# Mean of squares from two fp32r halves, split queries and row sums by a ones column in a two-layer encoder kernel

**Trace summary.** One profiled execution on the slowest core, in us unless ns is written; L12 is line 12 of the kernel. 1 busy time (PEld: TensorE's weight loads), 2 busy tenths in 40 slices (PEclk: granted clock), 3 DMA queues, 4 the chain that ended last, 5 costly groups with the idle time before them and its releaser, 6 DMA issues.

```text
span 359.5 us, 6160 instructions; the slowest of 8 cores (358.0 to 359.5 us)
## 1 busy us (share of the span) xinstructions
PE 349.3 (97%) x2050; PEld 290.1 (81%) x2050; DVE 253.6 (71%) x485; ACT 203.0 (56%) x322; POOL 6.9 (2%) x16
## 2 busy tenths in 40 slices
PE   8999999999999999999999999999999989999993
PEld 8887888888888888888888988898787765587672
DVE  4599598868877786487478557887459546697553
ACT  4794778457446726542663447374364348676742
POOL 2100200000000000000000000000000010000000
PEclk9999999999999999999999999999999999999999
DMA  7996833211301411240132013122309999940001
GB/s 180 298 307 230 224 93 105 73 58 55 113 11 59 118 58 31 74 111 21 59 109 67 2 60 118 58 91 87 117 3 272 313 311 289 335 177 2 0 2 58
DMA packets 12174, 42.72 MB, mean 119 GB/s; under 512 B 1280, under 2 KB 1552, under 8 KB 12016
## 3 DMA queue, kind: packets, MB, share of 16 engines
q1 hardware_dynamic: 11248, 39.33, 35.1%
q0 software_dynamic: 752, 2.99, 3.3%
q10 hardware_dynamic: 144, 0.02, 0.0%
HBM read 41.81 MB, written 0.52 MB: 118 GB/s over the span
## 4 chain that ended last, share of the span: by engine, by line
PE 93%; DVE 3%; issue 2%; ACT 1%; DVEq 0%; POOL 0%; ACTq 0%; POOLq 0%
PE ps L470 16%; PE ps L472 15%; PE ps L471 15%; PE ps L578 9%; PE ps L494 7%; PE ps L527 4%; PE ps L764 4%; PE ps L495 3%; PE ps L544 2%; PE ps L569 2%; PE ps L517 2%; PE ps L481 2%; PE ps L800 1%; PE ps L554 1%; PE ps L852 1%
## 5 line engine op out<-in xcount | busy, mean ns | idle before, releaser
L470 PE MATMUL ps<-h,w_hi 128*128 128x512 f32 x208 | 83.3, 400 | 0.0
L472 PE MATMUL ps<-h,w_lo 128*128 128x512 f32 x208 | 81.3, 391 | 0.0
L471 PE MATMUL ps<-h,w_hi 128*128 128x512 f32 x208 | 81.0, 389 | 0.0
L472 PEld LDWEIGHTS ps<-h,w_lo 128*128 128x128 f32 x208 | 39.0, 188 | 8.4
L470 PEld LDWEIGHTS ps<-h,w_hi 128*128 128x128 f32 x208 | 39.1, 188 | 7.7
L471 PEld LDWEIGHTS ps<-h,w_hi 128*128 128x128 f32 x208 | 39.1, 188 | 7.4
L1284 DVE TENSOR_TENSOR w_lo<-raw,w_hi 128x1024 fp32r<-128x1024 f32 x33 | 39.7, 1220 | 2.5 <-ACT w_hi L939 2.3
L494 PE MATMUL ps<-h,w_hi 128*128 128x384 f32 x128 | 38.7, 369 | 0.2 <-issue 0.2
L939 ACT CAST w_hi<-raw 128x1024 fp32r<-128x1024 f32 x33 | 34.2, 1041 | 1.5 <-PE ps L472 1.5
L495 PE MATMUL ps<-h,w_lo 128*128 128x192 f32 x128 | 32.1, 251 | 0.0
L1384 DVE TENSOR_TENSOR fs<-ps,rstd 128x1024 f32<-128x1024 f32 x8 | 9.8, 1223 | 21.1 <-PE ps L472 17.3
(11 more groups left out here) (262 smaller groups left out, 650.3 us busy)
## 6 DMA issues: line engine op xcount, KB each, us to landing
raw<-weights SPq DMA_DIRECT2D x37, 512.0 KB, 3.8
w_q<-weights SPq DMA_DIRECT2D x4, 1024.0 KB, 11.3
x_raw<-x_t SPq DMA_DIRECT2D x6, 512.0 KB, 11.0
raw<-weights SPq DMA_DIRECT2D x1, 2048.0 KB, 10.9
w_gate_late<-weights SPq DMA_DIRECT2D x1, 2048.0 KB, 23.2
w_out<-weights SPq DMA_DIRECT2D x1, 2048.0 KB, 28.8
w_q<-weights SPq DMA_DIRECT2D x1, 2048.0 KB, 14.6
raw_early<-early_rows SPq DMA_DIRECT2D x3, 384.0 KB, 9.9
```

What stands on the lines that cost most here:

```text
L470: pe.matmul(dst, w[0], v[0], start=start, stop=False)
L471: pe.matmul(dst, w[0], v[1], start=False, stop=False)
L472: return pe.matmul(dst, w[1], v[0], start=False, stop=stop)
```

**Timings so far.**

| | before |
|---|---|
| time, median of 3 | 361.07 us (360.98 to 361.16) |
| the profiled execution: its time, span of its slowest core | 361.08 us, 359.5 us |
| spans of the 8 cores | 358.0 to 359.5 us |
| TensorE clock granted, mean of each core | 0.996 to 0.999 |
| PE busy | 349.3 us (97%) |
| PEld busy | 290.1 us (81%) |
| DVE busy | 253.6 us (71%) |
| ACT busy | 203.0 us (56%) |
| chain that ended last | PE 93%, DVE 3%, issue 2%, ACT 1% |

**Computes.**

```python
def rmsnorm(x, gain):
    return x * rsqrt(mean(x * x, axis=-1) + 1e-6) * gain

for layer in range(2):
    h = rmsnorm(x, norm_pre[layer])
    y = hgrn2_mixer(h, ...) if layer == 0 else swa_sink_mixer(h, ...)
    x = x + rmsnorm(y, norm_post[layer])

def swa_sink_mixer(h, w_in, sinks, w_out):        # 16 query heads, 2 key heads, 64 wide
    q, k, v, gate = split(h @ w_in)               # D = 1024
    logits = q @ band(k).T / 8 - alibi            # 64 queries against 128 keys
    m = max(logits.max(-1), sink)
    e = exp(logits - m)
    p = e / (e.sum(-1) + exp(sink - m))
    return ((p @ band(v)) * silu(gate)) @ w_out
```

**Patch.** The warm-up has 14 products where it had 17. The mean of `x`'s squares is taken from a high and a low part of the sum in fp32r (four products of 512 columns) behind the first block of the last row, where it was two plain fp32 products before the last passes of row 6. In layer B's query projection the rows 4 to 7 go in three passes with weights split at the end of layer A; rows 0 to 3 stay plain fp32. A column of ones beside the values gives the softmax's row sums from TensorE, where ScalarE accumulated them in the exponentials. `head_output`, `head_mean` and `halo_out(4)`, `halo_out(5)` change places with `own_out`, the loads of `w_q` and `w_out` and the splits of the weights come in another order, and in the softmax some VectorE work comes in another order. The core of the diff, with one line of context:

```diff
-WARM_UP_FIRST = 17
+WARM_UP_FIRST = 14
...
 LATE_SPLIT = [*range(BLK_G, BLK_OUT_B + 8)]
+QUERY_SPLIT = [*range(BLK_Q + 4, BLK_Q + 8)]
...
     w_gate_lo, w_out_lo = z("w_gate_lo", [P, 4, KB * P], F32R), z("w_out_lo", [P, 4, KB * P], F32R)
+    q_hi = sb("q_hi", [P, 4, KB * P], F32R, offset=w_at + 4 * KB * P * 4)
...
     fs = sb("fs", [P, 2, T])
+    sums_at = at[0]
     log_sig = sb("log_sig", [P, T])
     v_dim = sb("v_dim", [P, T])
+    acc_parts = sb("acc_parts", [P, 2, T], F32R, offset=sums_at)
     spare_at = at[0]
...
     scores = sb("scores", [P, LOC + 2 * CHUNK])
+    state_at = at[0]
     state = sb("state", [P, P])
+    ones_r = sb("ones_r", [P, P], F32R, offset=state_at)
     assert at[0] <= nc.sbuf_usable_end, (at[0], nc.sbuf_usable_end)
...
+    DV = DH + 1
+
     def value_ps(qd):
-        return ps[:, 2 + qd % 2, qd // 2 * 256:qd // 2 * 256 + PER_QUAD * DH]
+        return ps[:, (2, 3, 5, 7)[qd], 0:PER_QUAD * DV].rearrange("p (h d) -> p h d", d=DV)
+
+    def value_dims(qd):
+
+        return value_ps(qd)[:, :, 0:DH] if qd < 2 else value_ps(qd)[:, :, 1:DV]
+
+    def value_sums(pair):
+
+        c = DH if pair == 0 else 0
+        banks = ps[:, 2:4] if pair == 0 else ps[:, 5:8:2]
+        return banks[:, :, c:c + (PER_QUAD - 1) * DV + 1:DV]
...
         if n < BLK_OUT_B + 4:
-            return w_out[:, n - BLK_OUT_B]
-        return w_q[:, n - BLK_OUT_B - 4]
+            return w_q[:, n - BLK_OUT_B]
+        return w_out[:, n - BLK_OUT_B - 4]
...
+        if n < BLK_K:
+            return q_hi[:, QUERY_SPLIT.index(n)]
         if n < BLK_OUT_B:
...
+        if n < BLK_K:
+            return late_r[n - BLK_Q][:]
         if n < BLK_G + 4:
...
         if n < BLK_OUT_B + 4:
-            return w_out_lo[:, n - BLK_OUT_B]
-        return late_r[n - BLK_OUT_B - 4][:]
+            return late_r[n - BLK_OUT_B][:]
+        return w_out_lo[:, n - BLK_OUT_B - 4]
...
             return S.rows_lo, len(ROW_GROUPS)
+        if n in QUERY_SPLIT:
+            return S.w_lo_ready, BLK_Q - EARLY_BLOCKS + QUERY_SPLIT.index(n) + 1
         return S.w_lo_ready, n - EARLY_BLOCKS + 1
...
     x1_norm, v_b, kb, vb = neg_f, q_loc, qg_raw, qg_sig
+    vb_dims = vb[:, 0:2, 0:KV * DV].rearrange("p b (g d) -> p b g d", g=KV)[:, :, :, 0:DH]
     own = slice(CHUNK, LOC)
...
             sp.wait_ge(S.block_used, BLK_OUT_A)
-            for i in range(4):
+            for i in (2, 3, 0, 1):
                 load_late(i, w_q[:, 2 * i:2 * i + 2])
...
             load_late(6, w_gate_late[:])
-            load_late(7, w_out[:])
             sp.wait_ge(S.block_used, BLK_Q + 4)
-            load_late(8, w_q[:, 0:4])
+            load_late(7, w_q[:, 0:4])
+            sp.wait_ge(S.block_used, BLK_K)
+            load_late(8, w_out[:])
...
             def x_mean():
-                pe.wait_ge(S.x_summed, KB - 1)
-                for half in range(2):
-                    last = pe.matmul(ps[:, 6 + half, :], ones[:], acc[:, half * HALF:(half + 1) * HALF],
-                                     start=True, stop=True)
+                pe.wait_ge(S.x_lo, parts_of_x(KB - 1, 0) + 1)
+                for part_of_sum in range(2):
+                    for half, c in enumerate(TOKEN_HALVES):
+                        last = pe.matmul(ps[:, 6 + half, :], ones_r[:], acc_parts[:, part_of_sum, c],
+                                         start=part_of_sum == 0, stop=part_of_sum == 1)
                 last.then_inc(S.x_mean, 1)
...
                 for half, v_part, w_part in order:
-                    if k == KB - 2 and (half, w_part) == (0, 1):
-                        x_mean()
                     for n in range(EARLY_BLOCKS):
...
                 last.then_inc(S.block_used, 1)
+                if n == 0:
+                    x_mean()
             pe.wait_ge(S.consts_loaded, 16)
...
-            def own_out(k):
+            def own_out(k, halves=(0, 1)):
...
                 pe.wait_ge(S.mixed_lo_ready, k + 1)
-                for g in range(2):
+                for g in halves:
                     n = BLK_OUT_A + 2 * (k // 2) + g
...
             prefix_state(last_head)
-            own_out(4)
+            own_out(4, (0,))
             head_output(last_head)
+            own_out(4, (1,))
+            head_mean(last_head)
             own_out(5)
-            head_mean(last_head)
+            own_out(6)
             halo_out(4)
-            own_out(6)
+            own_out(7)
             halo_out(5)
-            own_out(7)
             halo_out(6)
...
                     n = BLK_Q + 2 * (k // 2) + g
-                    if k % 2 == 0 and g == 0:
-                        late_ready(n)
-                    last = pe.matmul(ps[:, 6 + g, :], h1[:, k, own], late_rows(n)[:, k % 2],
-                                     start=k == 0, stop=k == KB - 1)
+                    if n in QUERY_SPLIT:
+                        pe.wait_ge(S.h1_lo_ready, 1)
+                        pe.wait_ge(*low_ready(n))
+                        last = three_pass(ps[:, 6 + g, :], (h1_hi[:, k], h1_lo[:, k]), part(late_parts(n), ALL, k % 2),
+                                          False, k == KB - 1)
+                    else:
+                        if k % 2 == 0 and g == 0:
+                            late_ready(n)
+                        last = pe.matmul(ps[:, 6 + g, :], h1[:, k, own], late_rows(n)[:, k % 2],
+                                         start=k == 0, stop=False)
                     if k % 2:
...
                 else:
-                    pe.wait_ge(S.values_scaled, qd - 1)
+                    pe.wait_ge(S.probs_t_late, 2)
                 for i in range(PER_QUAD):
...
                     for c in range(2):
-                        last = pe.matmul(value_ps(qd)[c * CHUNK:(c + 1) * CHUNK, i * DH:(i + 1) * DH],
+                        last = pe.matmul(value_ps(qd)[c * CHUNK:(c + 1) * CHUNK, i],
                                          probs_t[:, head, c * CHUNK:(c + 1) * CHUNK],
-                                         vb[:, c, g * DH:(g + 1) * DH], start=True, stop=True)
+                                         vb[:, c, g * DH:g * DH + DV], start=True, stop=True)
                 last.then_inc(S.pv_done, 1)
...
             a.activation(log1mlb[:], lb_col[:], ACT.Ln, scale=-1.0, bias=one_col[:])
+            act.wait_ge(S.x_summed, KB - 1)
+            a.copy(acc_parts[:, 0], acc[:]).then_inc(S.x_hi, 1)
             act.wait_ge(S.x_mean, 1)
...
+
+            def query_high(n):
+                act.wait_ge(late_loaded[max(i for i, first in enumerate(LATE_GROUPS) if first <= n)], 16)
+                act.wait_ge(S.block_used, BLK_OUT_A + SPLIT_SLOTS)
+                a.copy(late_high(n), late_blocks(n)).then_inc(S.w_hi_ready, 1)
...
             high(BLK_OUT_A + 7)
+            query_high(BLK_Q + 4)
+            query_high(BLK_Q + 5)
             keep_state(hd)
+            query_high(BLK_Q + 6)
             square_output(hd)
...
             mixed_high(hd)
+            query_high(BLK_Q + 7)
...
             inverse_rms(own_rms[:], x1_ssq[:], 1.0 / D, S.rms_logged, S.own_rms_ready, 3)
+            act.wait_ge(S.h1_odd, KB // 2)
+            act.wait_ge(S.h1_even, KB // 2)
+            a.copy(h1_hi[:], h1[:, :, own]).then_inc(S.h1_hi_ready, 1)
             late_high_part(BLK_G)
...
             late_high_part(BLK_G + 3)
-            act.wait_ge(S.h1_odd, KB // 2)
-            act.wait_ge(S.h1_even, KB // 2)
-            a.copy(h1_hi[:], h1[:, :, own]).then_inc(S.h1_hi_ready, 1)
             act.wait_ge(S.halo_mean, 1)
...
             act.wait_ge(S.vb_turned, 1)
-            a.copy(vb[:, :, 0:P], ps[:, 5, 0:2 * P].rearrange("p (b d) -> p b d", b=2)).then_inc(S.vb_ready, 1)
+            a.copy(vb_dims, ps[:, 5, 0:2 * P].rearrange("p (b g d) -> p b g d", b=2, g=KV)).then_inc(S.vb_ready, 1)
             for half in range(2):
...
                 for i in heads:
-                    last = a.activation(logits[:, i], logits[:, i], ACT.Exp, bias=neg_max[:, i:i + 1],
-                                        accum_out=row_sum[:, i:i + 1])
+                    last = a.activation(logits[:, i], logits[:, i], ACT.Exp, bias=neg_max[:, i:i + 1])
                 last.then_inc(S.exped, 1)
...
+            dve.wait_ge(S.buffers_set, 1)
+            v.tensor_copy(ones_r[:], ones[:])
+
             def x_low(k, c=slice(0, T)):
...
                     sum_squares(2)
+            dve.wait_ge(S.x_hi, parts_of_x(KB - 1, 0) + 1)
+            v.tensor_tensor(acc_parts[:, 1], acc[:], acc_parts[:, 0].bitcast(F32), ALU.subtract).then_inc(S.x_lo, 1)
             low(BLK["q", 0])
...
+
+            def query_low(n):
+                dve.wait_ge(S.w_hi_ready, BLK_Q - EARLY_BLOCKS + QUERY_SPLIT.index(n) + 1)
+                v.tensor_tensor(late_low(n), late_blocks(n), late_high(n).bitcast(F32), ALU.subtract)\
+                    .then_inc(S.w_lo_ready, 1)
...
             low(BLK_OUT_A + 7)
+            query_low(BLK_Q + 4)
+            query_low(BLK_Q + 5)
             norm_and_gate(hd)
```

(24 more changed lines are left out.)

**Predicted.** The prediction took TensorE to bound the kernel everywhere (busy 97% of the span). Gains of 0.5 (start), 1.5 (queries), 0.5 (entry into layer B) and 1.4 (softmax) sum to 3.9 us, giving 357.2 us, range 355.9 to 359.0.

**After the run.** New time over old: 0.9946, so faster.

The changed kernel takes 359.32 us (median of five executions), against 361.16 us before. The ratio is 0.9946, with a 95% interval of 0.9932 to 0.9959, so it is 1.8 us faster by the medians and 2.0 by the ratio; 357.2 us was forecast, with a range up to 359.0.

What follows compares the result with a forecast made beforehand.

Steps and rivals of the forecast that it cites:

- the start: Up to the first queries: 0.65 us from the warm-up, 0.9 from the mean, about 1 us lost waiting; net 0.5 us gain.
- The warm-up: At the kernel's beginning: six fewer instructions, about 0.2 us each, should start the projections some 0.65 us earlier.
- The queries: Layer B's query projection: eight products at 0.69 us in three passes, against 0.87 plain, save 1.5 us; splits fall into free time.
- The entry into layer B: own_out(7) ends earlier and one more halo product follows, so the 0.89 us wait for x1 shrinks by about 0.5 us.
- The softmax: Layer B's softmax: logits' waits vanish, output turn stays exposed; output projection about 1.4 us earlier relative to the work ahead.
- The strongest way to the other side: TensorE slow through first rows, wait behind late mean 3 us or more, row sums delay output turn: about 362.5 us.

**Why the prediction was wrong.**

The forecast was 357.2 us, a gain of 3.9 us. The gain was 1.8 us. The direction was right, and two steps failed: the start, which was put down as a gain and is a loss, and a late load that the sum leaves out.

**The main cause of the measured outcome.** TensorE has less to do and waits less in the second layer, and part of this is lost by a start that is slower. The three-pass queries bring 1.4 us (with them put back to plain fp32 the kernel took 360.6 us), the new order around the first layer's output projection 1.2 and the softmax about 1.4 (both from the traces alone). The start costs 1.1 us: with the start alone put back, mean and warm-up, the kernel took 358.1 us. The slowest cores lose up to 1.6 us more to a late load, 1.3 of it in one visible wait: with the halo's square and sum moved ahead of it the kernel took 358.2 us.

**The start: forecast 0.5 us of gain, measured about 1 us of loss.** This is the step that failed most. The prediction saw that the mean, put behind the last row's first block, is too near to the first queries, and forecast a wait of 1 us; it was 1.19. But it let the matter end there, as if only TensorE's next product were late. The same rstd sets VectorE's and ScalarE's work on the first head, and that chain was late too: the first prefix state came 26.5 us after the mean, 0.5 us of it in waiting. On average it started at 63.82 us against 62.85. With only the mean moved ahead of the last row the kernel took 357.6 us, so the placement alone cost 1.6 to 1.7 us. And the start was late before that chain: at the first queries, where the forecast had a gain of 0.5 us, it had lost 0.32 (42.31 us for 41.99). The shorter mean saved 0.8 us (1.07 for 1.88) and the first product came 0.45 us earlier, against a wait of 1.19; some 0.3 us more were lost before the mean and some 0.1 beside the wait.

**The warm-up: forecast 0.65 us, measured nothing certain.** The products of the first row start 0.45 us earlier on average. With 17 warm-up products in the changed kernel they started 0.85 us later, but the mean only 0.47. On two of the eight cores of the changed kernel TensorE waits 0.6 us in the first rows for copies of x, so the head start is in part spent in waiting. With 17 warm-up products in the changed kernel the time was 359.2 us, against 359.3 with 14.

**The queries: forecast 1.5 us, measured 1.3 to 1.4.** The price per product was nearly right: 0.87 us plain, and 0.71 in three passes where 0.69 was expected (four products in 2.84 us). The splits lay in free time, as forecast.

**What the prediction missed: a late load.** The prediction's sum has no term for a load in this stage. In the changed kernel the 2 MB with the first gate weights landed 15.6, 15.5 and 14.9 us after their issue on three cores and 10.1 to 13.2 on the others; before the change it was 9.6 to 12.6. ScalarE's order puts three splits of these weights ahead of the halo's square, and TensorE waited 1.3, 1.1 and 0.5 us for the halo mean on these three cores. This took back all of the queries' gain on the slowest core: from x1's turn to the keys it took 17.30 us, against 16.99 before the change and 15.69 on the cores without a late load.

**The entry into layer B: forecast 0.5 us, measured 1.2.** The 0.89 us wait for x1 vanished whole, and so did a gap of 0.2 us ahead of own_out(7), the last output product of the core's own tokens, which the sum had left out. The mechanism was as forecast, one more halo product behind own_out(7); the term was too small by 0.7 us, and that it hid a part of the loss at the start is luck.

**The softmax: forecast 1.4 us, measured 1.4 to 1.5.** On the slowest core the stretch from the keys to the output projection shrank from 29.37 to 27.88 us, averaged over the cores by 1.40. Two waits of 0.4 us for logits and one of 0.4 us for the low part of the gated output are gone, and the output turn still waits, 0.68 us for 0.45, as forecast.

**The strongest way to the other side** (a slow clock in the first rows, a wait of 3 us) didn't come: the granted clock of the changed kernel is 1.00 between 1.4 and 12 us on every core, the first three products with the low part of the weights take 0.84 to 0.86 us there as before the change, and the wait was 1.19 us.

Still open: why the 2 MB load takes longer. It took 12.4 to 13.3 us on the average core in the changed kernel and all six variants, against 11.3 before, issued within a microsecond or two of the same point. The 2 MB of `w_out`, which were issued about 1 us behind it before the change, now come after 310 us, so it isn't that load. Which of the reordered loads does it wasn't tried. Nor was the softmax taken apart into row sums and order.

**What to carry to other kernels.**

When a small product feeds a long chain on the other engines, count from it to every product that the chain releases, not only to the next one: here the mean's place set the start of a product 26 us on. Then cheapening it is worth less than having it early. On an engine that works in order, put work that hangs on a load behind work that doesn't: here the load's landing spread by 5.5 us over the cores, and the time is that of the slowest.

**What the hardware showed.**

- The same load, issued within 0.8 us on all cores, lands 10 to 16 us later depending on the core. In each stretch of 4 us between 272 and 300 us of the changed kernel the DMA engines of a core are busy for 89% of the time or more, and move some 250 to 370 GB/s. Taken two by two, cores 0 and 1, 2 and 3, 4 and 5, 6 and 7 took 13.2 and 10.1, 15.6 and 11.3, 15.5 and 10.5, 11.3 and 14.9 us in the changed kernel: one early and one late in each. This isn't a rule, as with 17 warm-up products cores 0 and 1 took 14.2 us both. The Trainium skill's page "HBM Reference", section "Specifications (TRN2)", says that the two cores of a pair share one HBM domain's bandwidth, about 358 GB/s each when both stream. The rates here, 298 to 313 GB/s averaged over these 28 us, lie somewhat below that share, with single stretches up to 366; that the sharing makes one core wait isn't shown.
- Eight ScalarE exponentials of 128x128 take 2.45 us without the accumulator reads, and 3.2 us with them (328.48 to 331.69 us before the change): each read is an instruction of 0.19 us, in part overlapped.
- Gains on a part of the cores need not add: the mean ahead of the last row gave 1.6 to 1.7 us, the halo ahead of the gate weights' splits 0.9 to 1.1, and both together 1.9. With an uncertainty of 0.5 us on each, this points that way and doesn't prove it.
